# A hybrid decoder layer on eight cores: prefix work inside each pair of heads, own rows first, root of the x norm on GpSimd

### Which function is being tuned?

```python
z = _rmsnorm(h, g_mix) @ w_in                 # w_in: 2048 x 6144
q, f, i, og, ga, gb = jnp.split(z, [...], axis=-1)
fgate = lb + (1.0 - lb) * sigmoid(f)          # forget gate
qh, kh, logf, vh = silu(q), 1.0 - fgate, log(fgate), i
o_meta, S = _gla_chunk(S0, q[:16], k[:16], v[:16], logf[:16])
S, o_rest = lax.scan(step, S, chunks_of_64)   # S: 128 x 128 for each head
o = o * lax.rsqrt(mean(o * o) + EPS) * hgrn_g
o_a = o * silu(og)
u = ga * sigmoid(gb)                          # convolution of width 31, group norm, silu -> o_b
h = h + concat([o_a, o_b]) @ w_out
hf = _rmsnorm(h, g_ffn)
h = h + (silu(hf @ w_gate) * (hf @ w_up)) @ w_down
```

### What was edited?

The prefix units of two heads move into the pair that uses them, so that a pair has 42 units. In the first pair the own rows come first, in the order in which own x tiles arrive, and the prefix last; in the others the prefix comes first. The x tiles are loaded in the order own, prefix, and are normalised between units of the first pair. The root of the x norm is add and power on GpSimd instead of Ln and Exp on ScalarE. The prefix values are 256 columns a unit instead of 512. The recurrence's 28 steps are spread over the 42 units. The arena is laid out anew: two buffers for the sample states instead of three, one `Snb` instead of two, a one-hot operand read from `identb`, tiles `hm_` and `Y_` instead of `hm3` and `Y3`. The first slabs of w_out and w_down are issued at other places in GpSimd's queue, and the final output is scaled and stored in three parts instead of two.

```diff
+        OWN = ([("of", m, bi) for m in range(2) for bi in range(3)], [("ov", 0, ti) for ti in range(9)],
+               [("q", m, bi) for m in range(2) for bi in range(3)], [("g", m, bi) for m in range(2) for bi in range(3)])
+        PRE = ([("pf", m, bi) for m in range(2) for bi in range(3)], [("pv", 0, ti) for ti in range(9)])
+        FIRST = [("of", 0, 0), ("ov", 0, 0), ("ov", 0, 1), ("of", 1, 0), ("ov", 0, 2), ("of", 0, 1), ("ov", 0, 3),
+                 ("of", 1, 1), ("ov", 0, 4), ("ov", 0, 5), ("of", 0, 2), ("of", 1, 2), ("ov", 0, 6), ("ov", 0, 7),
+                 ("ov", 0, 8)]
+        UN = [FIRST + OWN[2] + OWN[3] + PRE[0] + PRE[1]] + [PRE[0] + PRE[1] + OWN[0] + OWN[1] + OWN[2] + OWN[3]] * 3
+        NU = 42
+        X_AT = {0: (0, 1, 2, 3), 3: (4,), 5: (5,), 8: (6,), 10: (7, 8), 15: (9,), 16: (10,), 18: (11,), 19: (12,),
+                21: (13,), 22: (14,), 23: (15,), 24: (16,), 25: (17,)}
+            for _o, _st in ((5, ("t", 0, 0)), (6, ("t", 0, 1)), (9, ("t", 1, 0)), (10, ("t", 1, 1)), (15, ("s", 0)),
+                            (16, ("s", 1))):
+                PRE_AT[_u + _o].append((_gp,) + _st)
+        _slots = [u for u in range(3, NU) if u not in (5, 17, 20, 23)]
+        for _s in range(28):
+            REC_AT[_slots[_s * len(_slots) // 28]].append(_s)
...
# ScalarE, x_tile
-                e.activation(out=r, in_=ssb[0:n, i:i + 1], func=AF.Ln, bias=EPS).then_inc(a_x.on("ln", i), 1)
-                e.wait_ge(a_x.s, a_x.at("ln", i))
-                e.activation(out=r, in_=r, func=AF.Exp, scale=-0.5).then_inc(a_x.on("rs", i), 1)
-                if not (i < 9 and i % 2 == 0):
-                    e.wait_ge(a_x.s, a_x.at("rs", i))
-                    e.activation(out=xb[0:n, :], in_=x[0:n, :], func=AF.Copy, scale=r).then_inc(a_x.on("xn", i), 1)
+                if i % 2:
+                    e.wait_ge(g_x.s, g_x.at("rs", i))
+                    e.activation(out=xb[0:n, :], in_=x[0:n, :], func=AF.Copy,
+                                 scale=ssb[0:n, 32 + i:33 + i]).then_inc(a_x.on("xn", i), 1)
...
# GpSimd
+            def x_rs(i):
+                n = xtiles[i][1]
+                s, r = ssb[0:n, i:i + 1], ssb[0:n, 32 + i:33 + i]
+                e.wait_ge(a_x.s, a_x.at("sq", i))
+                e.tensor_scalar(out=s, in0=s, scalar1=EPS, scalar2=None, op0=ALU.add).then_inc(g_x.on("ms", i), 1)
+                e.wait_ge(g_x.s, g_x.at("ms", i))
+                e.tensor_tensor(out=r, in0=s, in1=mhalf[0:n, 0:1], op=ALU.pow).then_inc(g_x.on("rs", i), 1)
+            slab(0, 0)
+            slab(0, 1)
+            e.wait_ge(v_c.s, v_c.at("zero"))
+            for i in range(18):
+                if i == 5:
+                    slab(0, 2)
+                if i == 8:
+                    slab(0, 3)
+                x_rs(i)
...
             for gp in range(4):
                 for i, c0 in ((0, 5120), (1, 4096)):
                     c0 += gp * 256
                     k = (gp % 2) * 2 + i
                     if gp < 2:
...
                     else:
+                        if gp == 2 and i == 0:
+                            e.dma_start(out=wo[0], in_=w_out_v[:, :, 0:512]).then_inc(d_wo[0].on(by=16), 16)
                         e.wait_ge(p_cu.s, p_cu.at("a", 2 * (gp - 2) + 1, 2))
                     e.dma_start(out=wb[k], in_=w_in_v[:, :, c0:c0 + 256]).then_inc(d_wb[k].on("c", gp, by=16), 16)
...
             for fp in range(NFF // 2):
+                if fp == 18:
+                    e.wait_ge(d_hs[0].s, d_hs[0].at(6))
+                    down_slab(0)
                 for i, wv in enumerate((w_gate_v, w_up_v)):
...
-            for cb in range(8):
-                if cb == 0:
-                    e.wait_ge(v_hs.s, v_hs.at("hf"))
-                    e.wait_ge(p_out.s, p_out.at(31))
-                elif cb == 1:
-                    e.wait_ge(v_ff.s, v_ff.at(131))
-                else:
+            e.wait_ge(p_ff.s, p_ff.at("u", (NFF // 2 - 2) * 6 + 5))
+            down_slab(1)
+            for cb in range(2, 8):
```

More of the change, by code:

```diff
@@ L199, in build_nc @@
[L199 to L203, removed]
+        xT3 = w3(2456, 8560, 1070)
+        xTp3 = w3(11016, 8320, 1040)
+        mixA, mixB = w3(19336, 4160, 1040), w3(11016, 4160, 1040)
+        wb = [w3(23496 + i * 2048, 2048, 256) for i in range(4)]
+        th_ = [T(31688 + i * 3182, 1040) for i in range(2)]
+        A_ = [T(32728 + i * 3182, 1042) for i in range(2)]
@@ new lines, in build_nc @@
+        B_ = [T(33770 + i * 3182, 1100) for i in range(2)]
+        mA, mB = [a[:, 0:1024] for a in A_], [b[:, 0:1024] for b in B_]
+        pK = [b[:, 0:520].bitcast(BF) for b in B_]
+        pKd = [b[:, 520:1096].bitcast(BF).rearrange("p (t k) -> p t k", k=128) for b in B_]
+        Vp3 = w3(38052, 1152, 256)
+        q3_ = [w3(39204, 1040, 1040), w3(43452, 1040, 1040)]
+        V3_ = [w3(40244, 1152, 256), w3(44492, 1152, 256)]
+        Kt_ = [w3(41396, 1024, 1024), w3(45644, 1024, 1024)]
+        eb_ = [T(42420, 36), T(42456, 36)]
@@ new lines, in build_nc @@
+        fks_ = [T(42492, 64), T(42556, 64)]
+        Spre_ = [T(42620 + i * 256, 256).rearrange("p (m v) -> p m v", v=128) for i in range(2)]
+        oS = T(43132, 128)
+        oSq = T(43260, 64).bitcast(BF)
+        oSr = T(43324, 128)
+        Kdb = T(46668, 1024).bitcast(BF)
+        scm = T(47692, 256).bitcast(BF)
+        osq_ = [T(47948, 256).bitcast(BF), T(48204, 256).bitcast(BF)]
+        So = T(48460, 256)
+        rr = T(48716, 512)
+        Snb = T(49228, 512).bitcast(BF)
+        Shat_ = [T(49740 + i * 128, 128).bitcast(BF).rearrange("p (m v) -> p m v", v=128) for i in range(3)]
@@ new lines, in build_nc @@
+        Tst = [T(50124 + i * 256, 256).rearrange("p (m v) -> p m v", v=128) for i in range(4)]
+        S0_ = [T(51148 + i * 1024, 1024) for i in range(2)]
+        xin = [T(43452 + i * 2048, 2048) for i in range(3)]
+        xnb = [T(49596 + i * 1024, 1024).bitcast(BF) for i in range(2)]
+        U4_ = [T(a, 2104).bitcast(BF).rearrange("p (s t) -> p s t", t=1052) for a in (15176, 39880)]
+        ub_ = [T(17280 + i * 535, 535).bitcast(BF) for i in range(2)]
+        tb_ = [T(18350, 358), T(18708, 358), T(41984, 358)]
@@ new lines, in build_nc @@
+        u463 = cst[:, C_RM:C_RM + 368].rearrange("p (g t) -> p g t", t=46)
+        D4_ = [T(51644 + i * 512, 512).bitcast(BF).rearrange("p (s j c) -> p s j c", j=8, c=32) for i in range(2)]
+        csq = T(52668, 512).bitcast(BF)
+        prodb = [T(35784 + i * 512, 512).bitcast(BF) for i in range(4)]
+        scin, wrp = T(37832, 1024), T(38856, 1024)
+        cr_ = [scin, wrp]
+        tail = T(42420, 512)
+        cS = T(19066, 128)
+        cSq = T(19194, 64).bitcast(BF)
+        wo = [w3(a, 4096, 512) for a in (31688, 23496, 47548, 43452)]
@@ new lines, in build_nc @@
+        xin2 = [T(35784, 2048), T(37832, 2048)]
+        ht_ = [T(27592, 2048), T(29640, 2048)]
+        xnc = [T(39880, 1024).bitcast(BF), T(40904, 1024).bitcast(BF)]
+        xsT, hs2 = T(42932, 256), T(43188, 256)
+        hf3 = w3(2456, 8320, 1040)
+        wD = [w3(a, 2048, 256) for a in (15176, 17224, 49100, 51148)]
+        hm_ = [T(49100 - 520 * (c + 1), 520).bitcast(BF) for c in range(NFF)]
+        sgD = [T(19272, 352), T(19624, 352), T(19976, 352), cst[:, C_RM + 128:C_RM + 480]]
+        wE = [w3(20588, 5632, 256), w3(10776, 5632, 256)]
@@ L205, in build_nc @@
+        Y_ = [T(a, 2048).rearrange("p (t c) -> p t c", c=256)
+              for a in (2456, 4504, 6552, 8600, 16408, 18456, 49100, 51148)]
+        gfin = T(20588, 2048)
+        hq, yS = T(22636, 256), T(22892, 256)
         ptiles = [(i * 128, 128) for i in range(8)] + [(1024, 16)]
         mtiles = [(i * 128, 128) for i in range(8)] + [(1024, 46)]
-        xtiles = [(t0, n) for t0, n in ptiles] + [(1040 + t0, n) for t0, n in mtiles]
+        xtiles = [(1040 + t0, n) for t0, n in mtiles] + [(t0, n) for t0, n in ptiles]
@@ L284, in x_tile @@
                 e.wait_ge(v_c.s, v_c.at("identb"))
-                if i < 9 and i % 2 == 0:
+                if i % 2 == 0:
                     e.wait_ge(v_x.s, v_x.at("xn", i))
@@ L296, in x_tile @@
                     ins.then_inc(p_x.on(i, hf), 1)
[L298 to L344, removed]
-                    for k in range(16):
-                        ins = e.matmul(ps(b)[:, 0:n], wP[sf][:, k, m * 128:(m + 1) * 128], xTp3[:, k, c0:c0 + n],
-                                       start=(k == 0), stop=(k == 15))
-                    ins.then_inc(p_blk.on(n_), 1)
-                    n_ += 1
-                    if bi == 2 and h >= 1:
-                        pre_t(h - 1, 0)
-                    if bi == 0 and h >= 2:
-                        pre_t(h - 2, 1)
-                    if bi == 1 and h >= 2:
-                        pre_s(h - 2)
-                for i in OWN_AT.get(h, ()):
-                    x_tile(i)
@@ L358, in pe, with pre_step @@
-            pre_t(6, 1)
-            pre_s(6)
-            pre_t(7, 0)
-            pre_t(7, 1)
-            pre_s(7)
```

(152 more changed lines are left out.)

410 lines of the change are left out of this document (146 added, 264 removed).

### What did one profiled run look like?

One profiled execution on the slowest core, in us unless ns is written; L12 is line 12 of the kernel. 1 busy time (PEld: TensorE's weight loads), 2 busy tenths in 40 slices (PEclk: granted clock), 3 DMA queues, 4 the chain that ended last, 5 costly groups with the idle time before them and its releaser, 6 DMA issues.

```text
span 1981.2 us, 33001 instructions; the slowest of 8 cores (1945.6 to 1981.2 us)
## 1 busy us (share of the span) xinstructions
PE 1739.8 (88%) x13612; PEld 1196.8 (60%) x13612; DVE 478.7 (24%) x894; ACT 507.3 (26%) x929; POOL 144.8 (7%) x108
## 2 busy tenths in 40 slices
PE   2796679787788659899899999999999996999998
PEld 1354456555565435434566666666666676999987
DVE  3215442545453322224221111111111110000004
ACT  4224543464644434541010101010100100011101
POOL 0000001111102020000000000000000100000000
PEclk9997789998998889999799999999999998999998
DMA  9665164555565289673164566456645769454454
GB/s 232 142 86 110 47 96 64 97 89 96 88 97 104 57 149 166 122 173 140 54 97 59 78 86 81 58 76 86 83 57 74 94 110 206 66 76 60 60 81 173
DMA packets 259616, 196.59 MB, mean 99 GB/s; under 512 B 5115, under 2 KB 248187, under 8 KB 255151
## 3 DMA queue, kind: packets, MB, share of 16 engines
q0 software_dynamic: 202048, 111.15, 43.3%
q1 hardware_dynamic: 57421, 83.32, 14.0%
HBM read 270.98 MB, written 27.91 MB: 151 GB/s over the span
## 4 chain that ended last, share of the span: by engine, by line
PE 80%; ACT 6%; DVE 4%; issue 4%; DMA 4%; another core or an unknown queue 1%; SPq 1%; DVEq 0%; POOL 0%; ACTq 0%; POOLq 0%
PE PS L459 44%; PE PS L762 16%; PE PS L683 5%; PE PS L311 3%; PE PS L346 3%; DMA arena<-xall 2%; PE PS L481 2%; ACT arena L786 1%; DMA arena<-w_in 1%; PE PS L539 1%; DVE arena L1234 1%; PE PS L744 1%; ACT arena L795 1%; DVE arena L1243 1%
## 5 line engine op out<-in xcount | busy, mean ns | idle before, releaser
L459 PE MATMUL PS<-arena 128*128 128x344 bf16 (+3 forms) x6144 | 941.6, 316 | 17.6 <-DMA arena<-w_in 17.4
L459 PEld LDWEIGHTS PS<-arena 128*128 128x128 bf16 x6144 | 604.3, 99 | 338.7 <-issue 26.6
L762 PE MATMUL PS<-arena 128*128 128x256 bf16 x2816 | 314.8, 276 | 16.4 <-DMA arena<-w_down 15.5
L762 PEld LDWEIGHTS PS<-arena 128*128 128x128 bf16 x2816 | 278.1, 99 | 51.4 <-issue 16.8
L1033 ACT ACTIVATE arena<-PS 128x352 f32<-128x352 f32 (+1 forms) x132 | 60.7, 460 | 554.5 <-PE PS L459 554.5
L1457 DVE TENSOR_TENSOR arena<-PS,arena 128x352 bf16<-128x352 f32 (+1 forms) x132 | 68.6, 520 | 553.2 <-PE PS L459 553.2
L294 PE MATMUL PS<-arena 128*128 128x128 bf16 (+2 forms) x288 | 31.2, 296 | 92.9 <-ACT arena L795 62.1
L1051 ACT ACTIVATE arena<-arena 128x256 bf16<-128x256 f32 x64 | 26.7, 417 | 300.5 <-DVE arena L1489 300.5
L683 PE MATMUL PS<-arena 128*128 128x512 bf16 x448 | 102.7, 391 | 0.5 <-ACT arena L1022 0.5
L1489 DVE TENSOR_TENSOR arena<-PS,arena 128x256 f32<-128x256 f32 x64 | 27.2, 425 | 291.9 <-PE PS L762 283.4
L294 PEld LDWEIGHTS PS<-arena 128*128 128x128 bf16 (+2 forms) x288 | 27.2, 140 | 96.5 <-issue 96.5
(11 more groups left out here) (193 smaller groups left out, 1150.6 us busy)
## 6 DMA issues: line engine op xcount, KB each, us to landing
arena<-xall SPq DMA_DIRECT2D x24, 1024.0 KB, 9.1
arena<-w_in POOLq DMA_DIRECT2D x24, 1024.0 KB, 10.1
arena<-w_gate POOLq DMA_DIRECT2D x22, 1024.0 KB, 10.3
arena<-w_up POOLq DMA_DIRECT2D x22, 1024.0 KB, 14.4
arena<-w_down POOLq DMA_DIRECT2D x8, 2816.0 KB, 20.3
arena<-arena SPq DMA_DIRECT2D x128, 65.8 KB, 3.7
arena<-w_in POOLq DMA_DIRECT2D x4, 2048.0 KB, 36.6
arena<-sh SPq DMA_DIRECT2D x16, 512.0 KB, 4.3
```

The source lines that it names most:

```text
L459: ins = e.matmul(ps(b)[:, 0:n], w[:, k, m * 128:(m + 1) * 128], src3[:, k, c0:c0 + n], start=(k == 0), stop=(k == 15))
L762: ins = e.matmul(ps(j % 7)[:, 0:256], hm3[:, k, ti * 128:ti * 128 + 128], w[:, k, :], start=(k == 0), stop=(k == NFF - 1))
```

### How fast was the old version?

| what | value |
|---|---|
| median of 3 runs | 1975.72 us |
| profiled execution, its own time | 1982.73 us |
| span of its slowest core (core 3) | 1981.2 us |
| spans of the 8 cores | 1945.6 to 1981.2 us |
| granted TensorE clock, mean by core | 0.945 to 0.958 |
| TensorE busy | 1739.8 us (88%) |
| ScalarE, VectorE, GpSimd busy | 507.3, 478.7, 144.8 us |
| TensorE busy in the first 50 us | 10.8 us |
| DMA in the first 50 us | 232 GB/s |

### What happened to the run time?

The kernel now needs 3.3% more time.

The changed kernel takes 2040.35 us (median), the kernel before 1977.2 us in the same series: a ratio of 1.0329, 95% interval 1.0313 to 1.0344. It is slower by 3.3%, where 2.8% faster was forecast. The ratios, and every other time of this document, leave out slow executions, in which one half of the chip ran at a lower granted clock; without them the kernel before takes 1975.7 us and the changed one 2040.35.

The account below looks back on a forecast made before the run. TensorE was taken to bound the kernel, busy for 1739.8 of 1981.2 us. The terms 50 + 15 + 10 - 15 - 5 = 55 us led from 1976 to 1921 us, 8 times in 10 within 1882 to 1957.

Parts of the forecast that it names:

- 45 us idle at the start and 15 for later tiles: Prefix stage, before the x transposes: TensorE's idle time of 92.9 us falls to these two parts, about 35 us won.
- counter-sentence: Slower case: longer chain per x tile, all 18 stalling units at 5 us each, late slab 30: about 1990 us; slower 0.08.
- 15 us from the clock: Prefix stage: 15 us won from TensorE's slow granted clock, 0.78 and 0.74 from 150 to 250 us before.
- The recurrence, 15 us won: Waits at L435 and L430 (23.5 and 23.4 us): steps spread over 42 units instead of 27, 15 us won.
- The late slab, 15 us lost: Convolution's third slab pair, already 17.4 us late: w_out's first 4 MB issued ahead in the same queue, 15 us lost.
- w_down, 10 us won: w_down's first slab issued four slab pairs earlier: 15.5 us of waiting falls away, 5 given back, 10 us won.
- Values in 256 columns, 5 us lost: Prefix values: from 288 matmuls of 512 columns (64.1 us) to 576 of 256, 5 us lost.
- the give-back of 5 us: Gate slab: 5 of the 15.5 us from w_down's earlier first slab lost again, as 5.5 MB stand ahead of it.

### Why was the prediction wrong?

**The main cause.** The changed kernel is 65 us slower (2040.4 against 1975.7 us) because the norms of the x tiles run in lock step with TensorE's units. ScalarE has each tile's square right behind the eviction (the copy out of PSUM) of the very unit after which TensorE wants the tile. So eviction (0.5 us), square (1.9 us), root, scaling (1.3 to 2.0 us) and the signals between the engines lie open: TensorE waits 5.2 to 6.2 us at 11 of the 14 tiles behind the first four, and 10 to 11 us at two more, where ScalarE had the gates' exponentials ahead of the square as well. In all it waits 113.5 us for the 18 tiles, where it waited 92.9 before, and between 50 and 250 us its granted clock falls to 0.66 to 0.86. With nothing changed but the norms set two units earlier in the orders of ScalarE and VectorE, the wait is 53.3 us and the kernel takes 1968.8 us: 72 us less, which is more than the whole loss.

**The failed step: "45 us idle at the start and 15 for later tiles", 35 us won.** The start was better than forecast: the first four tiles cost 27.4 us of waiting. The later tiles failed: 86.1 us, where 15 were forecast. The step took twelve units of q and gate ahead of the prefix as cover for them. Cover needs the producer's instructions to be issued before the consumer runs dry. The rows show each engine working through its own program in order (ScalarE sat idle for 5.59 us beside a tile that it could have squared), and in that order ScalarE's tile stood behind the unit and not ahead of it. The kernel before had the same fault, but paid less for it: eight own tiles stood in pairs at four places, and the second tile's norm ran while the first was transposed, so it cost 2.7 us against 6.4 for the first. Two lines of ScalarE and two of TensorE from the trace before:

```profile
185.06 0.46 ACT L812 ACTIVATE arena<-PS 128x344 f32<-128x344 f32 x1 [2.59 <-PE PS L346]
185.41 1.90 ACT L786 ACTIVATE arena<-arena 128x2048 bf16<-128x2048 f32 x1
...
191.64 1.86 PE L294 MATMUL PS<-arena 128*128 128x128 bf16 x16 [6.40 <-ACT arena L795]
...
196.19 1.86 PE L294 MATMUL PS<-arena 128*128 128x128 bf16 x16 [2.68 <-ACT arena L795]
```

And its prefix values and gates ran from 100 to 150 us with TensorE busy for 49.4 of 50 us. The change broke that run up and put most tiles singly. The measured size of the term is 20.6 us lost instead of about 35 won. The forecast's own counter-sentence described this mechanism (the chain stalling the units in order, at 5 us a tile, to about 1990 us); all outcomes slower than before were given 0.08 together, although the trace before already showed ScalarE idle ahead of an eviction and a square (2.59 us above) and TensorE idle behind them.

**15 us from the clock: the wrong sign.** Up to the convolution TensorE was busy for 525.9 us before and 544.4 after (core 3 of both), 18.5 us more for the same columns. What it did while the granted clock stood at 0.66 to 0.80: busy for 24.2 to 25.7 us of each 50, with gaps of 5 to 11 us. A unit of 16 matmuls of 384 columns took 4.65 us behind a wait of 11.2 us, and 2.76 us where the engine had been busy. Of the 72 us won back by the earlier norms, 13.0 were busy time. So the lock step is paid twice. The Trainium skill, "TensorE: Matmul & The Clock Gate", Part 1, describes the array's clock as gated to 1.2 GHz by default and released to 2.4 GHz by activity; the trace agrees.

**The recurrence, 15 us won: right for the two waits named, wrong for the stage.** The two waits did fall, from 46.9 to 27.8 us, and one of 12.5 us went. But the samples' step waits 27.0 us, where it waited 8.2, and the prefix transposes, now in this stage, wait 16.8. The forecast counted the new steps on TensorE and did not read VectorE's order, where a copy of 0.48 us stands behind a scan and its neighbours of 4.4 us. All waits of the pair stage together went from 78 to 87 us. With VectorE's short steps set ahead of the long ones and nothing else changed, the kernel takes 2012.1 us, 28 less than the changed one.

**The late slab, 15 us lost: right.** TensorE's wait for the convolution's third slab pair grew from 17.4 to 33.0 us. With w_out's 4 MB issued behind the pair it is 19.4 us, so the order of issue decides here which lands late. That edit alone took only 6.5 us off the kernel, within the spread of its executions; on top of the earlier norms it took 17. The Trainium skill, "DMA: Bandwidth & Descriptors", in its section "Issuing engines are not separate DMA queues", says that transfers share the same 16 DMA engines and interleave whatever engine issues them; the trace shows those engines at a share of 0.86 to 1.14 from 750 to 850 us.

**w_down, 10 us won: right, with more.** The wait of 15.5 us is gone, the last stage fell from 360.9 to 344.9 us, and gate and up gave back only 1.8, not 5.

**Values in 256 columns, 5 us lost.** The value matmuls, own and prefix together, took 17.2 us more (137.3 to 154.5). At the full clock a unit of 16 with 256 columns takes 1.8 to 1.9 us, near half of the 3.56 us of one of 512 columns (64.1 us for 18). So the shape is worth at most the 5 us, and the rest is the clock again.

**What the forecast would have been right for.** With the three faults mended together, the norms two units earlier, w_out behind the slab pair and VectorE's short steps first, the same layout of work takes 1930.0 us (0.9782 of the kernel before, 0.9746 to 0.9819), 9 us above the forecast of 1921. That the two lie so close is in part luck, as the terms differ: the first four tiles wait 26 us and not 45, the later ones 28 and not 15. The sum was one of what the change makes possible, not of what its instruction orders do. Left open is what still waits in that kernel: 54.3 us for the tiles of x, 22.0 us for the slab pair, 26.3 us at the samples' step, and, on the slowest core, 12.0 us for a w_up slab that stands behind the earlier w_down slab in the queue (the give-back of 5 us in the forecast; 3.1 us in the changed kernel). None of these was tried further.

### What carries over to other kernels?

Work placed between units was hidden here only when its producer was issued ahead of the unit that was to hide it, on every engine of its chain. Before crediting cover, walk one item through the orders of all engines and ask what stands just ahead of its first instruction. A producer that is idle through the unit and starts when the consumer stops is the sign of it. A gap is to be priced twice on TensorE: its own length, and the slower clock of what follows (58.3 us of idle time and 13.0 of busy time came back with the earlier norms).

### What did the runs show of the hardware?

- GpSimd's add and power of one column took 0.22 and 0.57 us, some 1.3 us from the end of ScalarE's accumulator read to the scaling. With Ln and Exp back on ScalarE this stretch took 0.8 us where no table load fell in it (145.01 to 145.78) and 2.0 us where one did (156.89 to 158.85), and the kernel took 22 us more in all (2061.8 against 2040.4 us).
- A table load took 1.28 us and the next activation began 0.01 us behind it (156.97, 1.28, then 158.26). The Trainium skill, "ScalarE: Activation LUTs", in its section on what a table load costs, gives 1.283 us, and with a drain of 1.38 us about 2.66 us for a switch. The load agrees; the drain does not show here, where the instruction ahead ended 0.08 us before the load began, and the measurement decides.
- Moving short steps ahead of long ones on VectorE took 16 us of idle time from TensorE and 12 us of busy time (medians of the eight cores). The waits that it was aimed at were of up to 4.6 us each, spread over the pairs, and the clock gave back nearly as much as the gaps themselves.
